# Edges of stages: a product behind the last sum, turned lower parts ahead of a split, turns into six banks

## The chip, the cores and the metric

The kernel runs on one core of one Trainium2 chip. The metric is the time of one execution on the device, in microseconds. A core has TensorE (matrix products), VectorE, ScalarE and GpSimd, each with its own instruction queue, and SyncE, whose queue issues the DMAs here. TensorE writes into PSUM, which has eight banks; products come out of it through VectorE and ScalarE.

## The reference

Two models run one after the other on x of shape 256 x 1024, float32. The first has two layers:

```
for l in range(2):
    h = rms_norm(x, attn_norm[l]);  proj = h @ w_in[l]
    mix = concat(neighborhood, differential, dilated, latent attention of proj)
    x = x + mix @ w_o[l]
    h = rms_norm(x, ffn_norm[l])
    x = x + (silu(h @ w_gate[l]) * (h @ w_up[l])) @ w_down[l]
x = rms_norm(x, final_norm)
```

The second has two layers, each a half-weighted feed-forward, a mixer and another half-weighted feed-forward, each with an RMS norm ahead of it: `x = x + 0.5 * swiglu(...)`, then `x = x + mixer(...)`, then `x = x + 0.5 * swiglu(...)`. The mixer is stick-breaking attention in its first layer and sliding-window attention in its second.

## The kernel before

**Stages.** Ten in order: layer 0's mixer, feed-forward f0, layer 1's mixer, f1, (final norm) f2, stick-breaking (sb), f3, f4, sliding window (sw), f5. Each stage begins with x in rows and needs it turned: `hT_hi` and `hT_lo` hold eight chunks of 128 columns, transposed, each as an upper part (fp32r, made by ScalarE) and a lower part (the rest, made by VectorE at L1542). TensorE makes the transposes (L646, L647) into a bank of PSUM; the class `Turned` says which bank each of the eight turns goes to. TensorE waits for a bank until the lower part that was read from it is done.

**Weights** come as some 250 tiles of up to 1 MB in the order of `plan`, through three slots of `raw`. ScalarE makes a tile's upper part (`split`, L1181) and VectorE its lower part (`split`, L1533, from `raw` minus the upper part); SP loads tile n once the lower part of tile n-3 is done (L550 to L556). Products are made in three passes each, high by high, low by high, high by low (L636 to L638), of 128 rows by 256 or 512 columns. The RMS norm's factor is applied to the products, so TensorE need not wait for it.

**At the edge of two stages** TensorE adds up the last products of the old stage, half 0 (columns 0 to 511) first; VectorE adds them to x (`add_to_x`, L1645), for half 0 and then for half 1. Between the two, TensorE turns the first two, three or four chunks of the next stage (`NEXT`: three after a feed-forward); these lie in half 0. It turns chunk 3 when it enters the new stage, makes the products of the first tile with chunks 0 and 1, turns chunks 4 to 7, and goes on with chunk 2. VectorE's and ScalarE's queues follow an order written out by hand in `feed_forward` and `column_half`: on VectorE a feed-forward ends with the last sum into x and the split of the next stage's tile 1 (L1687); the next stage begins with the turn of chunk 3, the split of its tile 2, and the turns of chunks 4 to 7 (`turns_rest`, L1561) at the place that `turns_late` gives.

**f1 to f2** is special. The final norm's weights multiply x before f2 turns it (`times_gains`, L1552 to L1559, the product at L1558 into `final_x`, which lies in `proj`), once for each half; the norm's own factor comes later, and four multiplications (L1573) then bring x to its normed form, which f2's last sums need. `turns_rest` in f2 turns chunk 3, multiplies half 1, turns chunks 4 to 7, and then makes the four multiplications, for which it waits for GpSimd's factor (L2134).

```
def turns_rest(t_):
    if t_.name == "hf2":
        turn(t_, 3)
        times_gains(1)
    for n in range(4, KC):
        turn(t_, n)
```

Of the kernel before, what the change touches and what calls it, by code (L numbers as in the profile page):

```python
# [10 lines left out]
ALU = mybir.AluOpType  # L11
# [6 lines left out]
NT = S // P  # L18
KC = D // P
# [4 lines left out]
NFG = FF // FG  # L24
# [21 lines left out]
G_ATTN, G_FFN, G_NORM2, G_MLAQ, G_MLAKV, NG = 0, 16, 32, 80, 84, 86  # L46
# [124 lines left out]
def program(nc, i, out):  # L171
    ctx = ExitStack()
    with ctx:
# [9 lines left out]
        x = sb("x", [P, NT, D])  # L183
# [130 lines left out]
        final_x = proj[:, :, 0:D]  # L314
        final_gain = proj[:, 0, D:2 * D]
        MIXERS = (0, 1, "sb", "sw")
        AFTER_OUT = (2, 3, 0, 1, 4, 5, 6, 7)

        def x_ready(stage):
            return lambda c: [(added, (stage, c // 4, 1))]  # L320

        T = {0: Turned("h0", x, lambda c: [(d_x, "x0")] if c < 4 else [(d_x_late, "x1")], [2, 3, 4, 5], gains_at=G_ATTN, cols=cols),
             1: Turned("h1", x, x_ready("f0"), [2, 3, 4, 5], gains_at=G_ATTN + KC, cols=cols),
             "sb": Turned("hsb", x, x_ready("f2"), [2, 3, 4, 5], gains_at=G_NORM2 + KC, cols=cols),
             "sw": Turned("hsw", x, x_ready("f4"), [2, 3, 4, 5], gains_at=G_NORM2 + 4 * KC, cols=cols),
             "f0": Turned("hf0", x, x_ready(0), [4, 5, 6, 7], AFTER_OUT, G_FFN, cols),
             "f1": Turned("hf1", x, x_ready(1), [4, 5, 6, 7], AFTER_OUT, G_FFN + KC, cols),
             "f2": Turned("hf2", final_x, lambda c: [(final_y, c // 4)], [2, 3, 4, 5], gains_at=G_NORM2, cols=cols),
             "f3": Turned("hf3", x, x_ready("sb"), [4, 5, 6, 7], gains_at=G_NORM2 + 2 * KC, cols=cols),
             "f4": Turned("hf4", x, x_ready("f3"), [2, 3, 4, 5], gains_at=G_NORM2 + 3 * KC, cols=cols),  # L330
             "f5": Turned("hf5", x, x_ready("sw"), [4, 5, 6, 7], gains_at=G_NORM2 + 5 * KC, cols=cols)}

        mixT = Turned("mixsb", mix, lambda c: [(mixed, ("sb", c))], list(range(8)))
# [21 lines left out]
        y_ss, y_s2, y_mean1, y_r1 = cols(4), cols(2), cols(2), cols(2)  # L355
# [170 lines left out]
        def turns_late(m, g, n, half_):  # L526

            col, width, c_to, _ = columns_of(m, g)
            c0, places = places_of(m, g, n, g == 0, T[m].order, range(width // P if c_to is not None else NT))
            at = [c0 + k for j, k in places].index(T[m].order[2]) if g == 0 and n == 0 else -1  # L530
            return at >= 0 and at // (len(places) // 2) == half_
# [10 lines left out]
        NEXT_EARLY = {0: 4, 1: 3, "sb": 3, "sw": 3, "f0": 2, "f1": 2, "f2": 3, "f3": 4, "f4": 3, "f5": 4}  # L542
# [972 lines left out]
        def vector_program(e, w):  # L1515
# [19 lines left out]
            def turn(t_, n):  # L1535
                c, b = t_.order[n], t_.banks[n]
                src, hi, lo = ps[:, b, 0:S], hT_hi[:, c, :], hT_lo[:, c, :]
                w.wait_ge(hi_turned, (t_.name, n))
                if t_.gains_at is None:
                    e.tensor_tensor(lo, src, hi.bitcast(F32), ALU.subtract).then_inc(*lo_turned.inc((t_.name, n)))  # L1540
                else:
                    e.scalar_tensor_tensor(out=lo, in0=src, scalar=gain(t_.gains_at, c), in1=hi.bitcast(F32), op0=ALU.mult,  # L1542
                                           op1=ALU.subtract).then_inc(*lo_turned.inc((t_.name, n)))
# [8 lines left out]
            def times_gains(n):  # L1552

                a = slice(512 * n, 512 * n + 512)
                w.wait_ge(added, ("f1", n, 1))
                w.wait_ge(d_rows, "final")
                for t in range(NT):
                    last = e.tensor_tensor(final_x[:, t, a], x[:, t, a], final_gain[:, a], ALU.mult)  # L1558
                last.then_inc(*final_y.inc(n))  # L1559

            def turns_rest(t_):  # L1561
                if t_.name == "hf2":
                    turn(t_, 3)
                    times_gains(1)
                for n in range(4, KC):
                    turn(t_, n)
                if t_.name == "hf2":
                    w.wait_ge(rstd, "final")
                    for n in range(2):
                        for t in range(NT):  # L1570
                            a = slice(512 * n, 512 * n + 512)
                            w.wait_ge(final_y, n)
                            e.tensor_scalar(x[:, t, a], final_x[:, t, a], y_r1[:, t:t + 1], None, ALU.mult  # L1573
                                            ).then_inc(*final_x_done.inc((n, t)))

            def column_half(m, g, n, half_):
                tile_, t_ = in_tiles[m][g][n], T[m]
                if half_ == 0:
                    if g == 0 and n == 0:
                        for q in range(NEXT_EARLY[m], 4):  # L1580
                            turn(t_, q)
                    if m == "sb":
                        split(tile_ + 2)
                if m in (0, 1):
                    split(tile_ + 2, half_)
                if turns_late(m, g, n, half_):
                    turns_rest(t_)
                if m == "sw":
                    return
                for k in ended(m, g, n, half_):  # L1590
                    col, width, c_to, scales = columns_of(m, g)
                    b, done = (2 * g + k) % 3, evacuated(m, g, k)
                    if done[0] is proj_a:
                        continue
                    if c_to is not None and g == FIRST_TURNED[m] and k == 0:
                        copy_row(t_)

                    w.wait_ge(*((used, tile_) if k == 1 else (product, (m, g, k))))
                    if c_to is not None:
                        w.wait_ge(row_done, t_.name)  # L1600
                        e.scalar_tensor_tensor(out=qkT[:, c_to + 2 * k:c_to + 2 * k + 2, :],
                                               in0=ps[:, b, :].rearrange("p (c s) -> p c s", c=2), scalar=scales[k],
                                               in1=by_row(2), op0=ALU.mult, op1=ALU.mult).then_inc(*proj_v.inc((m, g, k)))
                    else:
                        w.wait_ge(rstd, t_.name)
                        e.tensor_scalar(proj[:, k, col:col + width], ps[:, b, 0:width], t_.r[:, k:k + 1], None, ALU.mult
                                        ).then_inc(*proj_v.inc((m, g, k)))
# [40 lines left out]
            def feed_forward(k):  # L1648
                t_ = T[f"f{k}"]
                ups, downs = ff_tiles[k]  # L1650
                for g in range(NFG):
                    if g == 0:
                        for n in range(NEXT_EARLY[f"f{k}"], 3 if k == 2 else 4):
                            turn(t_, n)
                    split(ups[g][0] + 2)
                    if g == 0:
                        turns_rest(t_)
                    if (k, g) == (1, 4):
                        rotary_angles()
                    if (k, g) == (1, 6):  # L1660
                        rotary_signs()
                    if g == 1:
                        gate(k, 0)
                        multiply(k, 0)
                    if g:
                        split_product(k, g - 1)
                    split(ups[g][1] + 2)
                    if g:
                        gate(k, g)
                        multiply(k, g)  # L1670
                    if g == NFG - 1:
                        split_product(k, g)
                    if g:
                        split(downs[g - 1] + 2)
                stage = f"f{k}"
                w.wait_ge(up_scaled, k)
                for t in range(NT):
                    add_to_x(stage, 0, t, (product, (stage, "down", 0, t)), scale_of[k][:, t:t + 1])
                if NEXT[stage]:
                    to, early = NEXT[stage]  # L1680
                    if to == "f2":
                        times_gains(0)
                    for n in range(early):
                        turn(T[to], n)
                add_to_x(stage, 1, 0, (product, (stage, "down", 1, 0)), scale_of[k][:, 0:1])
                add_to_x(stage, 1, 1, (used, downs[NFG - 1]), scale_of[k][:, 1:2])
                split(downs[NFG - 1] + 2)  # L1687

# [641 lines left out]
```

## Time and profile before

| | |
|---|---|
| median of 3 runs | 1664.02 us (1663.73 to 1665.09) |
| the profiled execution | 1662.49 us |
| its span, first to last instruction | 1660.7 us |
| mean granted clock of TensorE | 0.992 |
| TensorE busy | 1613.6 us (97%) |
| VectorE busy | 938.0 us (56%) |
| ScalarE busy | 776.7 us (47%) |
| GpSimd busy | 139.4 us (8%) |
| read from HBM | 271.53 MB, 164 GB/s over the span |

A time in the profile counts from the first instruction of the span. "PE" is TensorE's matmuls, "PEld" its weight loads, "DVE" VectorE, "ACT" ScalarE, "POOL" GpSimd, "SPq" SyncE's queue. "L1533" is line 1533 of the kernel, often that of a helper that all stages call. In a timeline's row, "[4.29 <-DVE proj L1558]" says that the engine had stood idle for 4.29 us and which instruction ended that. Matmuls follow one another faster than each lasts, so the distance between their starts is what one costs.

### The profile page before, as it was taken

To read this page: it belongs to the slowest core of one execution; us is meant where nothing else is said; L and a number is where in the kernel's file an instruction comes from. 1 tells how busy PE (TensorE), PEld (TensorE's weight loads), DVE (VectorE), ACT (ScalarE), POOL (GpSimd) and SP (SyncE) were. 2 spreads that over 40 slices of the span, in tenths; PEclk is the share of its full clock that TensorE was granted. 3 is DMA by queue.
4 is the path that set the end of the run, shared out by engine and by line. 5 is a ranking of instruction groups with operands and counts; after the bars stand their busy time and mean duration, and the time that the engine had idled before them with its cause. 6 is when DMAs were issued, how large, how long until landed. Compare 5 with 4: busy or idle time off the path is not lost.

```text
span 1660.7 us, 25771 instructions
## 1 busy us (share of the span) xinstructions
PE 1613.6 (97%) x11125; PEld 1469.3 (88%) x11125; DVE 938.0 (56%) x1166; ACT 776.7 (47%) x985; POOL 139.4 (8%) x174
## 2 busy tenths in 40 slices
PE   7999999999999998999999889999999998899999
PEld 6989999988899997999998779999999997589998
DVE  4866455567565555555464545455654557665544
ACT  4555433366453444433447554443533436553442
POOL 1240000122300000100000000000000002510000
PEclk9999999999999999999999999999999999999999
DMA  7534655643355554555553316555555553255552
GB/s 276 148 122 153 190 191 178 203 150 106 126 192 176 192 190 152 165 191 178 185 172 126 127 51 203 181 190 187 178 178 179 188 183 111 77 167 188 183 190 85
DMA packets 202652, 274.33 MB, mean 165 GB/s; under 512 B 14005, under 2 KB 164619, under 8 KB 202539
## 3 DMA queue, kind: packets, MB, share of 16 engines
q1 hardware_dynamic: 202398, 272.64, 50.9%
q8 instruction: 88, 1.44, 0.4%
q14 instruction: 26, 0.21, 0.0%
q10 hardware_dynamic: 140, 0.04, 0.0%
HBM read 271.53 MB, written 1.13 MB: 164 GB/s over the span
## 4 chain that ended last, share of the span: by engine, by line
PE 90%; DVE 5%; ACT 3%; DMA 1%; issue 1%; POOL 0%; ACTq 0%; SPq 0%; DVEq 0%
PE ps L636 28%; PE ps L637 27%; PE ps L638 27%; DVE w_lo L1533 2%; PE ps L819 1%; PE ps L829 1%; DVE work L2055 1%; PE ps L849 1%; PE ps L1001 1%; DVE hT_lo L1542 1%; DVE x L1645 1%; ACT work L1448 1%; ACT w_hi L1173 0%; DMA work<-in_t_table 0%; PE ps L843 0%
## 5 line engine op out<-in xcount | busy, mean ns | idle before, releaser
L1533 DVE TENSOR_TENSOR w_lo<-raw,w_hi 128x2048 fp32r<-128x2048 f32 (+1 forms) x219 | 500.5, 2286 | 441.1 <-ACT w_hi L1181 440.2
L636 PE MATMUL ps<-hT_hi,w_hi 128*128 128x256 f32 x2432 | 694.3, 285 | 0.4 <-DVE hT_lo L1542 0.4
L637 PE MATMUL ps<-hT_lo,w_hi 128*128 128x256 f32 x2432 | 688.5, 283 | 0.0
L638 PE MATMUL ps<-hT_hi,w_lo 128*128 128x256 f32 x2432 | 688.4, 283 | 0.0
L1181 ACT ACTIVATE w_hi<-raw 128x2048 fp32r<-128x2048 f32 (+1 forms) x219 | 417.9, 1909 | 414.6 <-PE ps L638 414.6
L636 PEld LDWEIGHTS ps<-hT_hi,w_hi 128*128 128x128 f32 x2432 | 466.3, 192 | 5.2 <-issue 1.5
L637 PEld LDWEIGHTS ps<-hT_lo,w_hi 128*128 128x128 f32 x2432 | 466.4, 192 | 3.3 <-issue 0.5
L638 PEld LDWEIGHTS ps<-hT_hi,w_lo 128*128 128x128 f32 x2432 | 466.3, 192 | 0.0
L636 PE MATMUL ps<-w_hi,ffT 128*128 128x512 f32 x560 | 222.3, 397 | 0.0
L637 PE MATMUL ps<-w_lo,ffT 128*128 128x512 f32 x560 | 221.2, 395 | 0.0
L638 PE MATMUL ps<-w_hi,ffT 128*128 128x512 f32 x560 | 221.1, 395 | 0.0
L1258 ACT ACTIVATE work<-work 128x512 f32<-128x512 f32 x66 | 41.7, 632 | 193.3 <-DVE work L1619 193.3
L636 PE MATMUL ps<-w_hi,hT_hi 128*128 128x256 f32 (+2 forms) x336 | 120.3, 358 | 11.0 <-DVE hT_lo L1540 8.0
L638 PEld LDWEIGHTS ps<-w_hi,ffT 128*128 128x128 f32 x560 | 105.0, 187 | 25.5
L636 PEld LDWEIGHTS ps<-w_hi,ffT 128*128 128x128 f32 x560 | 105.2, 188 | 23.9 <-issue 1.5
L637 PEld LDWEIGHTS ps<-w_lo,ffT 128*128 128x128 f32 x560 | 105.0, 187 | 22.2
L637 PE MATMUL ps<-w_lo,hT_hi 128*128 128x256 f32 (+2 forms) x336 | 114.0, 339 | 0.0
L638 PE MATMUL ps<-w_hi,hT_lo 128*128 128x256 f32 (+2 forms) x336 | 113.6, 338 | 0.0
L1523 DVE TENSOR_TENSOR w_lo<-raw,w_hi 128x1024 fp32r<-128x1024 f32 x66 | 89.3, 1364 | 24.9 <-ACT w_hi L1173 24.5
L2137 POOL TENSOR_TENSOR small<-small 128x2 f32<-128x2 f32 x11 | 2.1, 194 | 1009.5 <-ACT junk L1199 1009.5
L636 PEld LDWEIGHTS ps<-w_hi,hT_hi 128*128 128x128 f32 x336 | 66.0, 197 | 23.1 <-issue 13.0
L1629 DVE TENSOR_TENSOR work<-work,ps 128x512 f32<-128x512 f32 x66 | 45.4, 687 | 58.7 <-PE ps L638 48.7
(199 smaller groups left out, 1315.7 us busy)
## 6 DMA issues: line engine op xcount, KB each, us to landing
raw<-in_ffn_w_gate_up SPq DMA_DIRECT2D x176, 512.0 KB, 4.8
raw<-in_ffn_w_down SPq DMA_DIRECT2D x44, 1024.0 KB, 4.9
raw<-in_w_gate SPq DMA_DIRECT2D x44, 512.0 KB, 4.0
raw<-in_w_up SPq DMA_DIRECT2D x44, 512.0 KB, 5.0
raw<-in_w_down SPq DMA_DIRECT2D x22, 1024.0 KB, 4.9
raw<-in_w_in SPq DMA_DIRECT2D x18, 1024.0 KB, 6.0
raw<-in_sb_w_in SPq DMA_DIRECT2D x12, 1024.0 KB, 5.2
raw<-in_w_o SPq DMA_DIRECT2D x16, 512.0 KB, 4.4
```

Source lines behind the costliest of these rows:

```text
L636: e.matmul(o, a_hi, b_hi, start=start, stop=False)
L637: e.matmul(o, a_hi, b_lo, start=False, stop=False)
L638: return e.matmul(o, a_lo, b_hi, start=False, stop=stop)
L819: last = e.matmul(ps[:, 4 + k, S * t:S * t + S], q[k][t], ks[k], start=True, stop=True)
L829: last = e.transpose(ps[:, b, S * c + P * t:S * c + P * t + P], probs[n % 3][:, t, k, P * c:P * c + P], ident)
L849: last = e.matmul(ps[HD * k:HD * k + HD, SUM, 0:S], v[k][c], probsT[:, n % 2, k, c, :], start=c == 0, stop=c == 1)
L1001: last = e.matmul(ps[:, b, 0:384], later, lk[:, k, :], start=False, stop=True, skip_group_check=True)
L1181: e.activation(hi, r, ACT.Copy).then_inc(*hi_split.inc(n))
L1258: e.activation(s, s, ACT.Silu).then_inc(*silu_done.inc((k, g)))
L1523: e.tensor_tensor(lo[:, k], r[:, k], hi[:, k].bitcast(F32), ALU.subtract).then_inc(*lo_split.inc(n if half_ else (n, 0)))
L1533: e.tensor_tensor(lo, r, hi.bitcast(F32), ALU.subtract).then_inc(*lo_split.inc(n))
L1629: e.tensor_tensor(acts[:, 2 + g % 2, :], acts[:, g % 2, :], ps[:, b, :], ALU.mult).then_inc(*gated.inc((k, g)))
```

## The change

It touches the banks of five `Turned` objects and the order of VectorE's queue at edges of stages. Queues of TensorE, ScalarE, SP and GpSimd keep their order.

- The turns of layer 1, sb, sw, f2 and f4 go into the banks 2, 3, 4, 5, 6, 7, 2, 3 instead of 2, 3, 4, 5 twice. The stage ahead of each is a feed-forward, whose sums lie in banks 4 to 7, of which 6 and 7 hold half 1.
- f1 to f2: the product of half 1 with the final norm's weights stands directly behind the last sum into x. The splits of f2's tile 1 and tile 2 stand behind the turns of chunks 3 to 7, and the four multiplications behind both splits.
- f4 to sw: the split of sw's tile 1 stands behind the turns of chunks 4 to 7, no longer ahead of that of chunk 3.
- sb: the split of its tile 2 stands behind the turns of chunks 4 to 7.
- Layers 0 and 1: the second half of tile 2's split stands behind those turns.

```diff
+        AFTER_DOWN = [2, 3, 4, 5, 6, 7, 2, 3]
+        TURNS_FIRST = ("sw", "f2")
-             1: Turned("h1", x, x_ready("f0"), [2, 3, 4, 5], gains_at=G_ATTN + KC, cols=cols),
+             1: Turned("h1", x, x_ready("f0"), AFTER_DOWN, gains_at=G_ATTN + KC, cols=cols),
...
             def turns_rest(t_):
-                if t_.name == "hf2":
-                    turn(t_, 3)
-                    times_gains(1)
                 for n in range(4, KC):
                     turn(t_, n)
-                if t_.name == "hf2":
-                    w.wait_ge(rstd, "final")
-                    for n in range(2):
...
+            def final_norm():
+                w.wait_ge(rstd, "final")
+                for n in range(2):
+                    for t in range(NT):
+                        a = slice(512 * n, 512 * n + 512)
+                        w.wait_ge(final_y, n)
+                        e.tensor_scalar(x[:, t, a], final_x[:, t, a], y_r1[:, t:t + 1], None, ALU.mult
+                                        ).then_inc(*final_x_done.inc((n, t)))
 
             def column_half(m, g, n, half_):
...
-                    if m == "sb":
-                        split(tile_ + 2)
+                if turns_late(m, g, n, half_):
+                    turns_rest(t_)
+                    if m in TURNS_FIRST:
+                        split(tile_ + 1)
+                if m == "sb" and half_ == (1 if (g, n) == (0, 0) else 0):
+                    split(tile_ + 2)
                 if m in (0, 1):
                     split(tile_ + 2, half_)
-                if turns_late(m, g, n, half_):
-                    turns_rest(t_)
...
                     if g == 0:
-                        for n in range(NEXT_EARLY[f"f{k}"], 3 if k == 2 else 4):
+                        for n in range(NEXT_EARLY[f"f{k}"], 4):
                             turn(t_, n)
+                        if k == 2:
+                            turns_rest(t_)
+                            split(ups[0][1])
                     split(ups[g][0] + 2)
                     if g == 0:
-                        turns_rest(t_)
+                        if k == 2:
+                            final_norm()
+                        else:
+                            turns_rest(t_)
...
                 add_to_x(stage, 1, 1, (used, downs[NFG - 1]), scale_of[k][:, 1:2])
-                split(downs[NFG - 1] + 2)
+                if k == 1:
+                    times_gains(1)
+                if NEXT[stage] and NEXT[stage][0] not in TURNS_FIRST:
+                    split(downs[NFG - 1] + 2)
```

## Rows read from the trace of the kernel before

**Rows 1.** The page: busy time of the engines, and the chain by engine.

```profile
PE 1613.6 (97%) x11125; PEld 1469.3 (88%) x11125; DVE 938.0 (56%) x1166; ACT 776.7 (47%) x985; POOL 139.4 (8%) x174
...
PE 90%; DVE 5%; ACT 3%; DMA 1%; issue 1%; POOL 0%; ACTq 0%; SPq 0%; DVEq 0%
```

**Rows 2.** TensorE's waits, whole span: us in total, times, longest.

```profile
PE ps L646 <- DVE proj L1558: 5.1, 2, 4.3
...
PE ps L646 <- DVE hT_lo L1542: 2.6, 4, 1.7
```

**Rows 3.** Timeline, VectorE, f1 to f2: start us, us, engine, line, operation.

```profile
649.45 1.40 DVE L1645 SCALAR_TENSOR_TENSOR x<-ps,small,x 128x512 f32<-128x512 f32 x2
650.80 4.49 DVE L1533 TENSOR_TENSOR w_lo<-raw,w_hi 128x2048 fp32r<-128x2048 f32 x2
...
655.60 1.28 DVE L1558 TENSOR_TENSOR proj<-x,proj 128x512 f32<-128x512 f32 x2
658.18 1.76 DVE L1542 SCALAR_TENSOR_TENSOR hT_lo<-ps,gains,hT_hi 128x256 fp32r<-128x256 f32 x4 [1.29 <-ACT hT_hi L1190]
663.76 1.68 DVE L1573 TENSOR_SCALAR x<-proj,small 128x512 f32<-128x512 f32 x4 [3.82 <-POOL small L2134]
```

**Rows 4.** Timeline, TensorE, the same edge.

```profile
656.94 0.48 PE L646 MATMUL ps<-const,proj 128*128 128x128 f32 x1 [4.29 <-DVE proj L1558]
...
658.57 0.56 PE L636 MATMUL ps<-hT_hi,w_hi 128*128 128x256 f32 x1
...
662.50 0.28 PE L636 MATMUL ps<-hT_hi,w_hi 128*128 128x256 f32 x1
...
663.21 0.28 PE L636 MATMUL ps<-hT_hi,w_hi 128*128 128x256 f32 x1
```

**Rows 5.** Windows: stretch, length, PE, PEld, DVE, ACT, POOL busy, clock, DMA, GB/s.

```profile
658.57:662.60 4.03, 4.03 (x21) 4.03 (x20) 1.37 (x4) 3.78 (x11) 0.16 (x1) 0.52 0.45 156
941.00:949.00 8.00, 3.26 (x8) 2.64 (x9) 5.17 (x7) 6.69 (x9) 0.00 (x0) 0.79 0.00 0
1374.00:1390.00 16.00, 12.95 (x108) 12.51 (x107) 12.03 (x33) 10.53 (x22) 2.87 (x6) 1.00 0.26 77
```

**Rows 6.** Timeline, ScalarE, f1 to f2.

```profile
651.00 1.93 ACT L1181 ACTIVATE w_hi<-raw 128x2048 fp32r<-128x2048 f32 x1
657.67 1.75 ACT L1190 ACTIVATE hT_hi<-ps,gains 128x256 fp32r<-128x256 f32 x4 [4.74 <-PE ps L647]
```

**Rows 7.** Timeline, ScalarE, f3 to f4.

```profile
1185.31 1.59 ACT L1190 ACTIVATE hT_hi<-ps,gains 128x256 fp32r<-128x256 f32 x4
```

**Rows 8.** Timeline, TensorE: chunk 7's transpose at the four other edges, one later wait.

```profile
335.22 0.33 PE L646 MATMUL ps<-const,x 128*128 128x128 f32 x1 [0.42 <-DVE hT_lo L1542]
...
850.88 0.33 PE L646 MATMUL ps<-const,x 128*128 128x128 f32 x1 [0.25 <-DVE hT_lo L1542]
...
1185.95 0.33 PE L646 MATMUL ps<-const,x 128*128 128x128 f32 x1 [0.24 <-DVE hT_lo L1542]
...
1376.76 0.33 PE L646 MATMUL ps<-const,x 128*128 128x128 f32 x1 [1.68 <-DVE hT_lo L1542]
...
1388.64 0.66 PE L1046 MATMUL ps<-const,proj 128*128 128x128 f32 x4 [1.37 <-DVE proj L2037]
```

**Rows 9.** The page, DMA issues: KB each, median us from issue to landing.

```profile
raw<-in_ffn_w_gate_up SPq DMA_DIRECT2D x176, 512.0 KB, 4.8
```

**Rows 10.** Timeline, VectorE, f4 to sw.

```profile
1374.02 2.29 DVE L1533 TENSOR_TENSOR w_lo<-raw,w_hi 128x2048 fp32r<-128x2048 f32 x1
...
1381.19 0.29 DVE L1992 TENSOR_TENSOR proj<-ps,small 128x128 f32<-128x128 f32 x1 [2.92 <-PE ps L638]
```

**Rows 11.** Timeline, ScalarE, f4 to sw.

```profile
1374.68 1.20 ACT L1190 ACTIVATE hT_hi<-ps,gains 128x256 fp32r<-128x256 f32 x3 [0.34 <-PE ps L647]
```

**Rows 12.** Timeline, start of layer 0: TensorE's table product, VectorE's turns of chunks 4 to 7.

```profile
20.93 1.02 PE L949 MATMUL ps<-work 32*8 32x511 f32 x2 [1.19 <-DMA work<-in_t_table]
...
20.25 1.65 DVE L1542 SCALAR_TENSOR_TENSOR hT_lo<-ps,gains,hT_hi 128x256 fp32r<-128x256 f32 x4
```

More of the change, by code:

```diff
@@ L322, in program @@
         T = {0: Turned("h0", x, lambda c: [(d_x, "x0")] if c < 4 else [(d_x_late, "x1")], [2, 3, 4, 5], gains_at=G_ATTN, cols=cols),
-             1: Turned("h1", x, x_ready("f0"), [2, 3, 4, 5], gains_at=G_ATTN + KC, cols=cols),
-             "sb": Turned("hsb", x, x_ready("f2"), [2, 3, 4, 5], gains_at=G_NORM2 + KC, cols=cols),
-             "sw": Turned("hsw", x, x_ready("f4"), [2, 3, 4, 5], gains_at=G_NORM2 + 4 * KC, cols=cols),
+             1: Turned("h1", x, x_ready("f0"), AFTER_DOWN, gains_at=G_ATTN + KC, cols=cols),
+             "sb": Turned("hsb", x, x_ready("f2"), AFTER_DOWN, gains_at=G_NORM2 + KC, cols=cols),
+             "sw": Turned("hsw", x, x_ready("f4"), AFTER_DOWN, gains_at=G_NORM2 + 4 * KC, cols=cols),
              "f0": Turned("hf0", x, x_ready(0), [4, 5, 6, 7], AFTER_OUT, G_FFN, cols),
              "f1": Turned("hf1", x, x_ready(1), [4, 5, 6, 7], AFTER_OUT, G_FFN + KC, cols),
-             "f2": Turned("hf2", final_x, lambda c: [(final_y, c // 4)], [2, 3, 4, 5], gains_at=G_NORM2, cols=cols),
+             "f2": Turned("hf2", final_x, lambda c: [(final_y, c // 4)], AFTER_DOWN, gains_at=G_NORM2, cols=cols),
              "f3": Turned("hf3", x, x_ready("sb"), [4, 5, 6, 7], gains_at=G_NORM2 + 2 * KC, cols=cols),
-             "f4": Turned("hf4", x, x_ready("f3"), [2, 3, 4, 5], gains_at=G_NORM2 + 3 * KC, cols=cols),
+             "f4": Turned("hf4", x, x_ready("f3"), AFTER_DOWN, gains_at=G_NORM2 + 3 * KC, cols=cols),
              "f5": Turned("hf5", x, x_ready("sw"), [4, 5, 6, 7], gains_at=G_NORM2 + 5 * KC, cols=cols)}
@@ L1561, in turns_rest @@
             def turns_rest(t_):
-                if t_.name == "hf2":
-                    turn(t_, 3)
-                    times_gains(1)
                 for n in range(4, KC):
                     turn(t_, n)
-                if t_.name == "hf2":
-                    w.wait_ge(rstd, "final")
-                    for n in range(2):
[L1570 to L1574, printed above, removed]
+            def final_norm():
[6 more added lines that the diff above has]
+                                        ).then_inc(*final_x_done.inc((n, t)))
             def column_half(m, g, n, half_):
```

## The prediction

> **What bounds the kernel now.** I read the page first. TensorE is busy in 97% of the span and carries 90% of the chain that ended last [rows 1], so a step of VectorE or ScalarE is worth something only where TensorE stands still for it. The second view is the list of TensorE's own waits: of its 47 us outside busy time, 5.1 us go to the product with the final norm's weights (L1558) and 2.6 us, in four waits, to lower parts of turned chunks (L1542); these are the two kinds that the diff touches [rows 2]. Third come the timelines of VectorE, ScalarE and TensorE around the five edges between stages whose banks change: f0 to layer 1 (near 335 us), f1 to f2 (645 to 663), f2 to stick-breaking (851), f3 to f4 (1186), f4 to the sliding window (1374 to 1381).
>
> **The edge f1 to f2.** VectorE's queue there reads: last sums into x until 650.85; two splits of 128x2048, 4.49 us; the turn of chunk 3; the product of the second half (two instructions, 1.28 us); the turns of chunks 4 to 7 [rows 3]. TensorE can turn chunk 4 only behind that product: it starts at 656.94 after 4.29 us of idleness [rows 4]. Then it runs slowly: the granted clock is 0.52, that is mostly the 1.2 GHz level, in the stretch to 662.6 [rows 5]. Eighteen passes of 256 columns take from 658.57 to 662.50, 0.218 us each, where the six behind them take 0.118 each (662.50 to 663.21, the first product of the second weight tile) [rows 4].
>
> The change takes both splits out from ahead of the product: its queue is sum, product, turns 3 to 7, split of tile 1, split of tile 2.
> - The product runs from 650.85 to 652.1 (its 1.28 us). TensorE needs until about 652.5 for the products with chunks 0 and 1 that it has in hand (its idleness begins 4.29 us ahead of 656.94, of which some 0.15 is the tail of the last pass). So the transposes don't wait at all. Four chunks took 1.63 us at half speed (656.94 to 658.57), so 0.8 at full: 653.3. They need six free banks; banks 6 and 7 were emptied by the last two sums, 2 and 3 by the turns of chunks 0 and 1.
> - Then 24 passes with chunks 2 and 3 at 0.12: 2.9 us, to 656.2.
> - ScalarE is unchanged in its order and now sets the pace: its split of tile 2 runs 651.00 to 652.93 and stands ahead of its turns [rows 6]. Four of its turns in a row take 1.59 us at an edge where TensorE doesn't hold them back [rows 7], so until 654.5. VectorE's lower parts trail it by 0.5 us (659.42 against 659.94 in [rows 3, 6]): 655.0. The split of tile 1, now behind them, takes 2.3 us: 657.3.
> - So TensorE starts tile 1 at 657.3, after a new wait of 1.1 us, instead of at 663.21. Gain 5.9 us. As a check: idleness of 4.3 to 4.45 us removed, 0.8 us on the transposes and 1.75 us on the 24 passes (4.64 us from 658.57 to 663.21 against 2.9), less 1.1.
>
> This takes the clock to stay at 2.4 GHz through a wait of 1.1 us. The trace has such waits, 1.68 and 1.37 us between 1374 and 1390, with a granted clock of 1.00 throughout; the low clock follows longer ones: here 4.29 us, and in the stretch 941 to 949, of which TensorE worked less than half, the mean clock is 0.79 [rows 5, 8].
>
> What is pushed back: the four multiplications by the first factor (1.68 us, 663.76 [rows 3]) go behind the split of tile 2 (done at 659.5) and read a factor that ScalarE's squares bring some 5 us sooner than before; their first reader is the end of f2. SP loads tile n+3 when the lower part of n is done, so the load of f2's tile 4 is issued at 657.4, 4.3 us later. It lands 4.8 us after issue by the median [rows 9]: 662.3. TensorE wants that tile behind three others, at 657.3 + 3 x 5.8 = 674.7; with the upper and lower split before it (1.93 and 2.29 us), it must have landed by 670.4. Spare 8 us. Cost zero, and it becomes a cost only beyond that.
>
> **The edge f4 to the sliding window.** TensorE turns chunks 4, 5 and 6 by 1375 and then waits 1.68 us with chunk 7 [rows 8]: its bank, 5, was given to chunk 3, whose lower part stands on VectorE behind the split of 1374.02 [rows 10]. Both edits remove this: six banks, and that split goes behind the turns. TensorE turns all four and goes on with chunk 2. Gain 1.68 us, if what was pushed back isn't late: ScalarE's turns start at 1374.68 [rows 11], plus 1.59, plus 0.5 for VectorE, 1376.8, plus 2.3 for the split: tile 1 ready at 1379.1. TensorE ends tile 0 now at 1376.95 + 36 passes x 0.12 = 1381.3 (VectorE sees the first half of it at 1381.19 [rows 10]); 1.68 sooner is 1379.6. Spare 0.5 us. Everything behind (head norms, squares, the wait of 1.37 us before 1388.64) starts from those products and moves with them. Bounds: 1.7 gained, or nothing if the split is late by more than it gains; I take 1.7, as the margin is positive in every term.
>
> **The three short waits.** Chunk 7 waits 0.42 us at 335.22, 0.25 at 850.88 and 0.24 at 1185.95 for the bank of chunk 3 [rows 8]. Six banks remove them: 0.9 us together, bounds 0 and 0.9. The other moves there (layer 1: half a split behind the turns; stick-breaking: the split of its third tile behind them, 2.3 us later) delay tiles that TensorE wants more than 5 us later: zero. At the start of layer 0 the turns come half a split sooner on VectorE, but TensorE waits until 20.93 for the table of the position biases, and had lower part 4 at 20.65: zero [rows 12].
>
> **The sum.** 5.9 + 1.7 + 0.9 = 8.5 us. The profiled execution took 1662.49 (span 1660.7 and 1.8 around it), so it would take 1654.0. The median of the runs, 1664.02, is 1.5 above it: 1655.5 us, 0.5% faster. A measurement of this kernel tells about 0.2% (3.3 us) from no change.
>
> **The rivals.**
> - *The clock falls all the same* (chance 0.12). The 1.1 us of waiting that is left might be enough, behind a stage that has just ended. Before, about 5.6 us ran at the lower level behind the wait, 2.8 us more than at full speed. For it: a low stretch stands exactly here. Against it: 1374 to 1390 held 3.05 us of idleness in 16 at a clock of 1.00 [rows 5]. Time: 1655.5 + 2.8 = 1658.3. The Trainium skill ("TensorE: Matmul & The Clock Gate", A second HAM failure mode: psum-queue depth-cycling) says that short idle times of TensorE between groups of matmuls, if frequent enough, can bring the clock down and up again; by that rule the result is this rival's, and the stretch of 1374 to 1390 so far speaks against it.
> - *Tile 1 of the sliding window comes late* (0.09). The split behind the turns takes the place of the bank's wait, and all 1.7 us are given back: 1657.2. For it: a margin of only 0.5 us. Against it: each term of the margin is read from a row.
> - *The product's wait stays* (0.04): the change doesn't do what it says, because something else holds chunk 4 until about 656.9. Then only 1.7 + 0.9 are gained: 1661.4, no change by a measurement. Nothing in the queues of [rows 3, 6] would do it.
> - *Slower, by late weights* (0.02). Place: f2's tile 4, whose load is issued 4.3 us later. It costs nothing until it lands later than 670.4, 13 us after issue, and to be slower by 0.2% it would have to eat the 8.5 us and 3.3 more: a landing 25 us after issue, 1667.5 or more, against 4.8 us by the median [rows 9]. The move is also repeated at two other edges, with spares as large.
> - Better than forecast (0.03): no wait for tile 1 in f2, 1654.4 or less.
>
> **How the numbers follow.** The forecast has the other 0.70. Its own range is 1653 to 1658: its bounds (0.9 us of short waits, 1.1 us of new wait), plus some 1.5 us either way because the later low-clock stretches (that between 941 and 949, for one [rows 5]) can begin earlier or later once everything is shifted by 6 to 8 us; that figure is an estimate from the 2.8 us above, half of it. The range of 8 in 10 takes in the falling clock and the late tile: 1652.5 to 1659.5. Faster by over 0.2% (below 1660.7): forecast, the first two rivals and the better case, 0.94. Within 0.2%: 0.04. Slower: 0.02.
>
> **What would show it.** Right: no wait of TensorE before L646 on L1558 near 652, the product directly behind the last sums, a granted clock of 1.00 from 650 to 665, tile 1 of f2 starting near 657.3 in the old time, no waits of L646 on L1542 at the other four edges. Wrong: a clock near 0.5 in that stretch; a wait of TensorE before L636 on L1533 above 1.5 us in f2, or any at the start of the sliding window; ScalarE waiting for a DMA behind 660.

## The result and the profile after

The changed kernel took 1660.37 us (median of 9 runs, 1658.30 to 1661.46) against 1664.02 before (now nine runs, 1662.46 to 1666.61): ratio 0.9973, 95% interval 0.9963 to 0.9984. It is faster by 3.65 us, where 8.5 were forecast. Its profiled execution took 1659.69 us (span 1657.8).

The page of the changed kernel, busy time and chain by engine, answers to [rows 1]:

```profile
PE 1612.6 (97%) x11125; PEld 1468.9 (89%) x11125; DVE 938.1 (57%) x1166; ACT 777.7 (47%) x985; POOL 144.6 (9%) x174
...
PE 89%; ACT 4%; DVE 3%; POOL 1%; DMA 1%; issue 1%; ACTq 0%; SPq 0%; DVEq 0%
```

GpSimd has appeared in the chain and is busy for 5 us more, with the same 174 instructions. TensorE's waits (us in total, times, longest), against [rows 2]:

```profile
PE ps L660 <- POOL row_diag L2175: 2.7, 2, 2.3
...
PE ps L639 <- DVE w_lo L1536: 0.9, 1, 0.9
...
PE ps L649 <- DVE proj L1561: 0.8, 1, 0.8
```

The wait for the product fell from 5.1 us to 0.8 (its first half, at 647), and all four waits of the transposes for a lower part (2.6 us) are gone. There are two new ones: 0.9 us for the split of tile 1, which the prediction has (1.1), and 2.7 us for `row_diag`, which it doesn't have. `row_diag` is GpSimd's diagonal of the norm's factor; TensorE multiplies it with ones (L660, L657 before) to get the factor as a row, in the middle of the second group's first tile.

VectorE's timeline from f1 to f2 in the changed kernel, against [rows 3]:

```profile
649.17 1.41 DVE L1648 SCALAR_TENSOR_TENSOR x<-ps,small,x 128x512 f32<-128x512 f32 x2
650.61 1.29 DVE L1561 TENSOR_TENSOR proj<-x,proj 128x512 f32<-128x512 f32 x2
651.82 0.48 DVE L1545 SCALAR_TENSOR_TENSOR hT_lo<-ps,gains,hT_hi 128x256 fp32r<-128x256 f32 x1
653.13 1.66 DVE L1545 SCALAR_TENSOR_TENSOR hT_lo<-ps,gains,hT_hi 128x256 fp32r<-128x256 f32 x4 [0.84 <-ACT hT_hi L1193]
654.71 4.48 DVE L1536 TENSOR_TENSOR w_lo<-raw,w_hi 128x2048 fp32r<-128x2048 f32 x2
660.37 1.68 DVE L1574 TENSOR_SCALAR x<-proj,small 128x512 f32<-128x512 f32 x4 [1.18 <-POOL small L2146]
662.14 2.29 DVE L1536 TENSOR_TENSOR w_lo<-raw,w_hi 128x2048 fp32r<-128x2048 f32 x1
```

TensorE's there, against [rows 4]:

```profile
657.05 0.39 PE L639 MATMUL ps<-hT_hi,w_hi 128*128 128x256 f32 x1 [0.93 <-DVE w_lo L1536]
...
668.28 0.48 PE L660 MATMUL ps<-row_diag,const 128*128 128x256 f32 x1 [2.34 <-POOL row_diag L2175]
```

The queue is the one that was forecast, and tile 1 starts at 657.05 instead of 663.21. The rows ahead are 0.28 us earlier (649.17 against 649.45), so 5.9 us are gained up to here. Eleven microseconds later 2.34 us are lost. The windows of the changed kernel (columns as in [rows 5]) show what follows the wait: full clock until 668, then a mean of 0.72 over six microseconds.

```profile
664.00:668.00 4.00, 1.94 (x17) 1.73 (x15) 2.72 (x2) 1.01 (x1) 3.82 (x4) 1.00 0.65 196
668.00:674.00 6.00, 5.72 (x33) 5.67 (x34) 2.50 (x4) 1.89 (x3) 0.42 (x2) 0.72 0.68 242
```

GpSimd's timeline in the same execution names the holder:

```profile
657.23 2.02 POOL L2149 TENSOR_TENSOR small<-small 128x2 f32<-128x2 f32 x1 [187.39 <-ACT junk L1202]
...
660.44 0.47 POOL L2149 TENSOR_TENSOR small<-small 128x2 f32<-128x2 f32 x1
...
662.18 2.81 POOL L2146 TENSOR_TENSOR small<-small 128x2 f32<-128x2 f32 x1
665.07 2.33 POOL L2167 TENSOR_TENSOR small<-small 128x2 f32<-128x2 f32 x1
667.50 0.73 POOL L2175 TENSOR_SCALAR row_diag<-const,small 128x128 f32<-128x128 f32 x2
```

All but the last work on two columns. The sum at 657.23 lies beside the split of tile 2. The power (`ALU.pow`, which makes the norm's factor) at 662.18 begins 0.04 us behind VectorE's split of 662.14 and ends 0.56 us behind its end; the same instruction takes 0.72 us where no split runs. The next, at 665.07, begins with the split of tile 4 and lasts as long. The Trainium skill ("SBUF — State Buffer", Who interferes with whom) says that a VectorE instruction with two inputs in SBUF contends with a GpSimd instruction that reads SBUF, through a shared read interface, and that the order of issue decides which of them waits. The rows above agree. In e2 below an instruction of GpSimd that was recorded 0.19 us ahead of a split was held all the same, so a start that is recorded first is not enough.

One measure serves from here on: the time from the start of f1's last two sums (649.45 before) to f2's first sum into x (842.12 before). It is 192.67 us before and 190.97 in this profile.

### The profile page after: what moved, and what is told of

Read it like the earlier page. It is cut to its first block, busy times and chain, and to the rows that moved or that the text cites. A ratio compares the mean times of both kernels' runs of the same rounds, so it can differ in the third digit from the quotient of the medians.

```text
span 1657.8 us, 25771 instructions
## 1 busy us (share of the span) xinstructions
PE 1612.6 (97%) x11125; PEld 1468.9 (89%) x11125; DVE 938.1 (57%) x1166; ACT 777.7 (47%) x985; POOL 144.6 (9%) x174
## 4 chain that ended last, share of the span: by engine, by line
PE 89%; ACT 4%; DVE 3%; POOL 1%; DMA 1%; issue 1%; ACTq 0%; SPq 0%; DVEq 0%
PE ps L639 27%; PE ps L640 27%; PE ps L641 27%; PE ps L822 1%; PE ps L832 1%; DVE w_lo L1536 1%; DVE work L2067 1%; PE ps L852 1%; ACT w_hi L1184 1%; PE ps L1004 1%; ACT work L1451 1%; ACT hT_hi L1193 1%; ACT w_hi L1176 0%; DMA work<-in_t_table 0%; PE ps L846 0%
```

## The experiments

Baselines in a table are of the kernel before, run on the same chip in the same session. The last column is the measure just named, in the profile of each.

| kernel | median us (runs) | before | ratio, 95% interval | f1's last sums to f2's first |
|---|---|---|---|---|
| changed | 1660.37 (9) | 1664.02 | 0.9963 to 0.9984 | 190.97 |
| e1 row product later | 1655.21 (6) | 1664.74 | 0.9927 to 0.9953 | 186.88 |
| e2 split in parts | 1656.94 (6) | 1664.74 | 0.9939 to 0.9965 | 189.46 |
| e3 f2 undone | 1662.38 (12) | 1664.74 | 0.9975 to 0.9993 | 191.76 |
| e4 f2 alone | 1660.24 (12) | 1664.74 | 0.9964 to 0.9981 | 186.88 |
| e5 changed again | 1655.31 (5) | 1664.56 | 0.9933 to 0.9958 | 186.90 |
| e6 before again | 1662.37 (1) | 1664.56 | | 192.57 |
| e7 VectorE waits | 1655.43 (6) | 1664.56 | 0.9928 to 0.9954 | 186.88 |
| e8 banks alone | 1662.94 (11) | 1664.56 | 0.9982 to 1.0000 | 192.57 |
| e9 GpSimd later | 1660.98 (7) | 1664.85 | 0.9964 to 0.9986 | 190.98 |
| e10 squaring moved | 1656.28 (5) | 1664.85 | 0.9936 to 0.9961 | 186.89 |
| e11 e7 and e10 | 1655.65 (5) | 1664.85 | 0.9936 to 0.9961 | 186.89 |
| e12 changed, third | 1654.57 (5) | 1664.85 | 0.9927 to 0.9955 | 186.89 |

### e1: the row product later

```diff
-                    if g == 1 and part == 0 and at == 7:
+                    if g == 1 and (part, at) == ((1, 0) if k == 2 else (0, 7)):
                         row_sums(t_)
```

> Changed kernel, with one edit: in f2, TensorE issues the row-sum product (L660, which waits for GpSimd's row_diag) behind the first passes of the second group's second tile instead of in the middle of its first, some 4.3 us later. Theory (the expected gain was eaten at that product: it waits 2.34 us for GpSimd, and the low clock that follows costs some 2 us more): no wait of TensorE for row_diag in f2, granted clock 1.00 from 665 to 676, about 4.2 us less than the changed kernel, 1656.2. Rival (the loss lies in the low-clock stretches of the later stages, and this wait only takes the place of another one): the wait goes, the time stays within 1 us of 1660.4.

1655.21 us, 9.5 less than before. No wait for `row_diag` in f2, the clock stays full, and the edge takes 186.88 us, 4.1 less than in the changed kernel's profile. That fits the theory. But the GpSimd rows of this profile have the power at 0.82 us too, without having been touched: something else had moved, and this profile doesn't test the edit against a late `row_diag`. By an estimate it would hold: TensorE asks for `row_diag` 19.9 us behind the start of f1's last sums here, and the slow chain of the first profile was done 19.1 us behind it.

### e2: the splits in parts

```diff
+                if n in (ff_tiles[2][0][0][1], *ff_tiles[2][0][1], ff_tiles[2][1][0]):
+                    for k in range(plan[n][0]):
+                        last = e.tensor_tensor(lo[:, k], r[:, k], hi[:, k].bitcast(F32), ALU.subtract)
+                    last.then_inc(*lo_split.inc(n))
+                    return
                 e.tensor_tensor(lo, r, hi.bitcast(F32), ALU.subtract).then_inc(*lo_split.inc(n))
```

> Changed kernel, with one edit: VectorE makes the lower parts of f2's tiles 1 to 4 in four instructions of 128x512 (two of 128x1024 for tile 4) instead of one of 128x2048. Theory (GpSimd's small instructions between 657 and 667 are held by VectorE's splits, which read two operands from SBUF, each until the split that runs ends): the three long ones (2.02, 2.81 and 2.33 us) fall below 1 us, row_diag is done near 665 instead of 668.2, TensorE's wait for it is gone or below 0.5 us, the clock stays at 1.00 and the time is about 1656.2. Rival (GpSimd's chain is as long as it is, and only starts too late for a TensorE that is now early): row_diag still at 668, time 1660.4 or a little more.

Both missed. Two of the three long instructions became longer (2.02 to 2.45 us, 2.81 to 3.23), the third shorter (2.33 to 1.01), and the diagonals took 1.57 us instead of 0.73, so that `row_diag` was done at 667.8, near the rival's 668, at a time well under the rival's. VectorE's splits of tiles 3 and 4 in this kernel, and GpSimd's rows:

```profile
662.04 2.48 DVE L1538 TENSOR_TENSOR w_lo<-raw,w_hi 128x512 fp32r<-128x512 f32 x4
664.89 2.36 DVE L1538 TENSOR_TENSOR w_lo<-raw,w_hi 128x1024 fp32r<-128x1024 f32 x2 [0.37 <-ACT w_hi L1184]
```
```profile
661.85 3.23 POOL L2151 TENSOR_TENSOR small<-small 128x2 f32<-128x2 f32 x1
665.16 1.01 POOL L2172 TENSOR_TENSOR small<-small 128x2 f32<-128x2 f32 x1
666.27 1.57 POOL L2180 TENSOR_SCALAR row_diag<-const,small 128x128 f32<-128x128 f32 x2
```

The power, recorded 0.19 us ahead of the first of four parts, was held through all four and ended 0.56 us behind the last. The product at 665.16 was let in between the two parts of tile 4: it ended at 666.17, when the first part had ended (666.12) and the second had begun (666.03). Why it was let in there and not between the shorter parts isn't shown. TensorE waited 2.1 us for `row_diag`. Yet the clock did not fall behind this wait:

```profile
668.00:674.00 6.00, 6.00 (x49) 5.95 (x50) 2.69 (x5) 3.07 (x3) 0.03 (x1) 1.00 0.61 235
```

So this run has the wait without the low clock. The edge takes 189.46 us, 2.6 more than in e1: 2.12 of this wait, 0.2 because tile 1, split in parts, is waited for longer (1.14 us against 0.93), and 0.3 not accounted for. The changed kernel's edge takes 1.5 more than that. Its own low clock can be read directly:

```profile
669.20:672.60 3.40, 3.40 (x19) 3.40 (x18) 1.83 (x4) 1.26 (x2) 0.00 (x0) 0.50 0.82 304
```

3.4 us at half the clock cost 1.7.

### e3 and e4: f2's part undone, and alone

e3 restores VectorE's order between f1 and f2 in the changed kernel (`TURNS_FIRST = ("sw",)`, no `times_gains(1)` behind f1's last sum, `turns_rest` as before for hf2, the four multiplications behind it). e4 puts that part alone, with its banks, into the kernel before.

> Changed kernel with VectorE's order between f1 and f2 as before the change; the six banks and the other moves stay. Theory (f2's part as it stands is worth 1.7 us net, the rest 2.6 by the steps of the prediction): TensorE waits 4.3 us for the product again, GpSimd's row_diag is in time, and the time is 1661.4 to 1662.1. Rival (f2's part is worth its 5.9 us and the loss comes from the other edges' moves): 1666.

> Kernel before with the f1 to f2 part alone (the product directly behind the last sum, the splits of tiles 1 and 2 behind the turns, the four multiplications behind both, six banks for these turns). Theory: TensorE's wait for the product falls from 4.3 us to nothing or 0.1, tile 1 starts 5.9 us earlier, a wait of 2 to 2.5 us for row_diag and a low clock come in 9 us later; gain 1.7, time 1662.3. Rival (the other moves cause the wait for row_diag): gain 5.9, time 1658.1.

e3: 1662.38, 2.4 us less than before, as the theory has it (2.6); the wait for the product is back at 4.3 us. Part of it is chance: the low clock behind that wait is shorter in this profile (a mean of 0.72 from 658 to 664, where the kernel before has 0.60 from 656 to 664), and the edge takes 0.9 us less than before for it. e4: 1660.24, 4.5 us less (interval 3.2 to 6.0), between the two. Its profile shows neither the wait for `row_diag` nor a low clock behind the edge: 186.88 us, 5.8 gained. So f2's part can bring 5.8 of its 5.9, and "row_diag comes late" is not a property of the change alone.

### e5, e6 and e12: the same kernels again

> The changed kernel itself, for a second profiled execution. In its first one GpSimd's power (L2146) started 0.04 us behind a split of VectorE and took 2.81 us; with f2's part alone it started 0.3 us ahead of it and took 0.82, TensorE didn't wait, and f2 was 4.1 us shorter. Theory (a race that an execution decides either way, by about a tenth of a microsecond): in the profile either both appear (power near 2.8, wait near 2.3) or neither (power 0.8, wait 0), never one without the other; from the sum into x at 649 to that at 842 the gain over before is 1.7 or 5.8. Rival (something in the changed kernel holds GpSimd always): the same 2.81 and 2.34 again, gain 1.7.

> The kernel before itself, for a second profiled execution. Theory (part of what the profiles show is chance of an execution): the first sum into x comes within 4 us of 136.8, the stick-breaking stage (sum at 846.8 to sum at 987.5, 140.7 us) differs by up to 2 us, the edges that no edit touches agree within 0.1. Rival (the changed kernels' longer stick-breaking stage, 142.1 to 142.5 us in three of four profiles, is caused by the change): 140.7 again.

> The changed kernel itself, third look. Its nine first runs took 1658.3 to 1661.5, its five later ones 1654.5 to 1657.2. Theory (a race): either group again, with a profile that fits: power of 2.8 us and a wait of 2.3 with about 1660, or 0.8 and none with about 1655. Rival (the race has no part in the times): a profile with a wait and a time near 1655, or the reverse.

The changed kernel, unedited, took 1655.31 in e5 and 1654.57 in e12. The experiments were run in three sessions on three chips: e1 to e4 on one, e5 to e8 on a second, e9 to e12 on a third. None of these ten runs lies above 1657.4, none of the first nine below 1658.3; only one of the nine has a profile, for the others the time alone tells which way they went. The baselines agree within 0.9 us. Both profiles show no wait for `row_diag` in f2 and an edge of 186.9 us. GpSimd in e5:

```profile
659.91 0.19 POOL L2149 TENSOR_TENSOR small<-small 128x2 f32<-128x2 f32 x1
...
661.30 0.82 POOL L2146 TENSOR_TENSOR small<-small 128x2 f32<-128x2 f32 x1
662.20 1.75 POOL L2167 TENSOR_TENSOR small<-small 128x2 f32<-128x2 f32 x1
664.05 0.73 POOL L2175 TENSOR_SCALAR row_diag<-const,small 128x128 f32<-128x128 f32 x2
```

and VectorE, the four multiplications and the split of tile 3:

```profile
659.87 1.70 DVE L1574 TENSOR_SCALAR x<-proj,small 128x512 f32<-128x512 f32 x4 [1.18 <-POOL small L2146]
661.60 2.29 DVE L1536 TENSOR_TENSOR w_lo<-raw,w_hi 128x2048 fp32r<-128x2048 f32 x1
```

Here GpSimd's sum starts 0.04 us behind VectorE's first multiplication and takes 0.19 us; in the first profile it started 0.07 behind and took 0.47. That difference of 0.3 us decides whether the power starts ahead of the split (661.30 against 661.60) or behind it (662.18 against 662.14), and so whether `row_diag` is ready 4.9 or 7.8 us after that sum began. In e5 only the product is held, by the split of tile 3, and the diagonals begin half a microsecond ahead of the split of tile 4 (664.55). In the first profile the power is held by tile 3's split, and the product by tile 4's.

e6 says how far profiles of one kernel agree. The kernel before gave the same edges within 0.1 us. The stick-breaking stage (sum at 846.78 to sum at 987.51) took 140.63 us against 140.73, which was the rival's sign. The changed kernel's three profiles have 142.08, 142.50 and 140.32 there; the third shows that the change doesn't always bring the longer ones. Whether it brings them more often stays open.

### e7: VectorE waits for row_diag

```diff
+                    if (k, g) == (2, 0):
+                        w.wait_ge(row_diagged, "hf2")
                     split(ups[g][1] + 2)
```

> Changed kernel, with one edit: in f2 VectorE waits for GpSimd's row_diag ahead of the split of tile 3, so that this split can't hold GpSimd. Theory: GpSimd's power takes 0.8 us and its product behind it well under 1, row_diag is done by 664.5 instead of 668.2, TensorE doesn't wait for it, tile 3's split ends by 666.8 while TensorE wants it at 668.6; the clock stays at 1.00; 1655 to 1656 in every run, that is 9 us less than before. Rival (GpSimd's chain is long by itself): VectorE only waits longer, tile 3 comes late, TensorE waits for it: 1660 to 1662.

1655.43 us, with single runs from 1652.95 to 1657.54. GpSimd's chain, now without a split beside it:

```profile
661.73 0.82 POOL L2148 TENSOR_TENSOR small<-small 128x2 f32<-128x2 f32 x1
662.63 0.20 POOL L2169 TENSOR_TENSOR small<-small 128x2 f32<-128x2 f32 x1
662.93 0.73 POOL L2177 TENSOR_SCALAR row_diag<-const,small 128x128 f32<-128x128 f32 x2
```

The product behind the power takes 0.20 us, where it took 2.33 and, in e5, 1.75. `row_diag` is done by 663.7. VectorE's split of tile 3 waits 1.7 us for it, and TensorE waits for neither. The unedited kernel took 1655.31 in the same session, so the run shows that the edit removes the hold and costs nothing, not yet that it gains.

### e8: the banks alone

```diff
-             1: Turned("h1", x, x_ready("f0"), [2, 3, 4, 5], gains_at=G_ATTN + KC, cols=cols),
+             1: Turned("h1", x, x_ready("f0"), [2, 3, 4, 5, 6, 7, 2, 3], gains_at=G_ATTN + KC, cols=cols),
```

and so for sb, sw, f2 and f4.

> Kernel before with the six banks alone; VectorE's order stays. By the steps of the prediction: nothing at f1 to f2 (the turns wait for the product anyway); 0.25 each at stick-breaking and f4; 0.4 at layer 1; at the sliding window half of the 1.68 us, since chunk 7 no longer waits for its bank but the products with chunk 3 then wait for its lower part behind the split. Sum 1.8, 1662.9. Rival (VectorE's order alone does it): 1664.7, no change.

1662.94 against 1664.56: 1.6 us less, with an interval from 3.0 less to no change. The profile, edge by edge, is in the table further down: nothing at layer 1 and at stick-breaking, where 0.4 and 0.25 were expected, 0.4 at f4, 0.9 at the sliding window.

### e9, e10 and e11: GpSimd later, and its squaring earlier

```diff
                     w.wait_ge(squared, (t_.name, 1, 1))
+                    e.tensor_tensor(y_mean, y_r1, y_r1, ALU.mult)
+                    e.tensor_tensor(y_r, y_r1, y_r1, ALU.mult)
                     sum_squares(t_.ss, t_.s2, t_.name)
```

is e9. e10 moves the line of `y_rr` ahead of that wait instead, and e11 has it with e7's edit.

> Changed kernel, with one edit: GpSimd makes two more small products (results not used, about 0.27 us each) in f2's norm, ahead of its sum of squares, so its power starts about 0.25 us behind the start of VectorE's split of tile 3 instead of 0.3 us ahead of it. Theory (the order of these two decides): GpSimd's power takes 2.5 to 2.8 us, row_diag is done 4 us later than without the edit, TensorE waits 2 to 2.6 us for it, and the time is 1658 to 1660.5 in all rounds, like the changed kernel's first nine runs. Rival (the wait of the first profile had another cause): half a microsecond more on GpSimd, which TensorE doesn't see; 1655.3, like the changed kernel's last five runs.

> Changed kernel, with one edit: GpSimd squares the final norm's factor ahead of its wait for f2's squares, not behind, so its chain is one instruction (0.3 us) shorter. Theory: power starts 0.5 to 0.6 us ahead of the split and is never held; no wait for row_diag; 1655.3 in all rounds. Rival (GpSimd can be held however early it is): some rounds near 1660.

> The changed kernel with the edits of both e7_wait_row and e10_pool_earlier: the version that should beat both kernels whichever way the race goes. 1655.3, no wait of TensorE for row_diag in f2; not faster than e7_wait_row, since neither edit is on TensorE's path once the wait is gone.

e9 brings the slow outcome back on the very chip where the unedited kernel took 1654.57: 1660.98 us, a wait of 2.3 us for `row_diag`, the low clock behind it, 190.98 us for the edge. The instruction that was held was another than expected. The power, behind it, took 0.70:

```profile
662.25 2.24 POOL L2143 TENSOR_SCALAR small<-small 128x2 f32<-128x2 f32 x1
664.58 0.70 POOL L2146 TENSOR_TENSOR small<-small 128x2 f32<-128x2 f32 x1
665.36 2.07 POOL L2169 TENSOR_TENSOR small<-small 128x2 f32<-128x2 f32 x1
```

An instruction is held at each of the splits of tiles 3 and 4, and the time is the same whichever it is. e10: 1656.28, no wait in f2, but the margin did not grow. The squaring and the sum both stand behind the final norm's factor, so the edit only swapped them; the chain was no shorter, and the power started 1.40 us behind the first of the two, as in e5 (1.39), and again 0.3 us ahead of the split (663.64 against 663.94). e11: 1655.65. e1, e7, e10 and e11 can't be told apart, nor from e5 and e12. All beat the kernel before by 8.6 to 10.3 us. By what the rows show, e7's wait and e1's later product should take away the race, the one for VectorE, the other for TensorE. Neither was run in a session in which the unedited kernel is seen to go the slow way, so that they cure it is argued and not shown.

## Why the prediction was wrong

The measured 1660.37 lies above the range, 1652.5 to 1659.5. Edge by edge, in microseconds gained on the profile before (differences of the sums into x at either end):

| edge | forecast | changed | e5 | banks alone |
|---|---|---|---|---|
| f0 to layer 1 | 0.42 | 0.89 | 0.89 | 0.00 |
| f1 to f2 | 5.9 | 1.70 | 5.77 | 0.10 |
| f2 to stick-breaking | 0.25 | 0.01 | 0.01 | 0.02 |
| f3 to f4 | 0.24 | 0.40 | 0.40 | 0.40 |
| f4 to sliding window | 1.68 | 1.85 | 1.96 | 0.93 |

(At stick-breaking the difference is taken to the split at 862.50, ahead of the low clock further on.)

**The step that failed** is "what is pushed back" at f1 to f2. It followed VectorE's own work and the loads, and priced both at nothing, rightly: no load came late. It said that GpSimd's factor comes 5 us sooner, and never asked what GpSimd does afterwards. (The chain began 5.2 us sooner, the factor came 3.4 sooner, since the sum ahead of it took 2.02 us beside the split of tile 2.) The split of tile 2 was moved beside the start of GpSimd's chain of small instructions, those of tiles 3 and 4 now meet its end, and TensorE, 5.9 us ahead of its old time, now asks for the end of that chain at 666 instead of 671.85. From its first sum to its diagonals the chain takes 8.1 us before and in e5, and 11.0 in the first profile. Before, it ended about 1.3 us ahead of TensorE. Now it ends 0.5 us ahead, or 2.3 late, by a race. The price was in the trace before: one such product of two columns had taken 2.16 us at 667.52, beside a split at 667.34.

```profile
667.34 2.29 DVE L1533 TENSOR_TENSOR w_lo<-raw,w_hi 128x2048 fp32r<-128x2048 f32 x1 [1.90 <-ACT w_hi L1181]
```
```profile
667.52 2.16 POOL L2155 TENSOR_TENSOR small<-small 128x2 f32<-128x2 f32 x1
669.78 0.73 POOL L2163 TENSOR_SCALAR row_diag<-const,small 128x128 f32<-128x128 f32 x2
```
```profile
671.85 0.60 PE L657 MATMUL ps<-row_diag,const 128*128 128x256 f32 x2
```

The slow outcome costs 4.1 us (190.97 less 186.90): 2.34 of waiting and 1.7 of low clock. Where the race goes well, in e5 and e12, the kernel takes 1655.31 and 1654.57, and the forecast was 1655.5. As far as GpSimd goes that is luck: the chain ends 0.5 us ahead of TensorE, by a race that 0.3 us decides, and the prediction had not looked at it.

**The gain at f1 to f2 without that**: 5.9 forecast; 5.77 to 5.79 in seven profiles. The terms too: product at 650.61, directly behind the sums; new wait for tile 1 of 0.93 against 1.1.

**The clock.** The forecast, that it stays full through the wait of 1.1 us, held: 14 us from 651 to 665 at 1.00. So the rival "the clock falls all the same", which gave that wait as its cause, was wrong. The clock fell later, behind the wait of 2.34 us that the prediction didn't have. The nearest of the listed times, 1661.4, belongs to the rival "the product's wait stays", and that wait was gone.

```profile
651.00:665.00 14.00, 13.07 (x110) 12.87 (x109) 11.32 (x14) 12.61 (x23) 7.16 (x8) 1.00 0.44 151
```

**The sliding window.** 1.85 against 1.68, and the margin was about as small as forecast (0.5): the split of tile 1 behind the turns ends at 1378.01, and TensorE begins tile 1 at 1378.41, without having waited. VectorE takes the first half of tile 0 at 1378.25:

```profile
1374.16 1.66 DVE L1545 SCALAR_TENSOR_TENSOR hT_lo<-ps,gains,hT_hi 128x256 fp32r<-128x256 f32 x4 [0.32 <-ACT hT_hi L1193]
1375.73 2.28 DVE L1536 TENSOR_TENSOR w_lo<-raw,w_hi 128x2048 fp32r<-128x2048 f32 x1
1378.25 0.29 DVE L2004 TENSOR_TENSOR proj<-ps,small 128x128 f32<-128x128 f32 x1 [0.23 <-PE ps L641]
```

e8 shows that the banks alone bring half of it (0.93); the other half comes with VectorE's order. The order alone was not run.

**The short waits.** Forecast 0.9 together; got 1.3. Two single steps missed. At layer 1, the half split behind the turns was priced at zero; e8 gains nothing there from banks alone, so the 0.89 needs that move. In e8 the wait for the bank is gone, and TensorE waits instead for the lower part of chunk 4, which stands behind the half split:

```profile
339.59 0.43 PE L636 MATMUL ps<-w_hi,hT_hi 128*128 128x416 f32 x1 [0.69 <-DVE hT_lo L1542]
```

And at stick-breaking the 0.25 us was spent on the row product again. GpSimd's diagonals are held by VectorE's split of tile 3 (both of the changed kernel):

```profile
854.22 2.83 POOL L2175 TENSOR_SCALAR row_diag<-const,small 128x128 f32<-128x128 f32 x2
```
```profile
857.11 0.70 PE L660 MATMUL ps<-row_diag,const 128*128 128x256 f32 x2 [0.34 <-POOL row_diag L2175]
```

e8 has the same, with 0.27 us. It is the failed step once more, in small. Here too the trace before had the held diagonals: they were done at 859.06, and TensorE's product started at 859.11, so there was no room for it to come sooner.

**The rest of the sum**: the start of the kernel and the low clock in stick-breaking. The first sum into x comes between 136.79 and 141.01 in the profiles. The latest is e4's, whose start is that of the kernel before, so it isn't an edit that moves it. From 20 to 30 us the mean clock is 1.00 in the seven profiles in which that sum comes by 137.5, and 0.66 to 0.83 in the seven others. The stick-breaking stage takes 140.3 to 142.5. Between them they account for most of the 3 to 5 us between runs of one kernel; the range had 1.5 for them. In the changed kernel's first profile they take back 1.9 of the 4.9 us that the five edges gain.

**What stays open**: why the first nine runs, by their times, went one way and the ten later ones the other. Nine and ten alike don't look like a choice that each execution makes by itself. Whether the chip, the placement of the program or something else sets those hundredths of a microsecond wasn't tried.

## What to carry to other kernels

When a step is moved, list what runs beside its new place on every engine that shares something with it, not only what queues behind it; small instructions on GpSimd beside long two-operand instructions of VectorE took as long as those here. When TensorE is made earlier, look at every value it asks for in the next 20 us, and at how much earlier that one is. And measure a kernel in more than one session before believing a difference of 0.3%: this one had two values, 5 us apart, with identical code.

## What was not expected of the hardware

- GpSimd's instructions on 128x2 took 0.19 to 0.82 us where no split held them, and 1.75 to 3.23 beside VectorE's whole splits or the one in four parts. Cutting a split into four did not let GpSimd in; between the two parts of another it was let in (1.01 us).
- The order of the recorded starts doesn't settle who is held. The power was not held when it started 0.30 us ahead of a split (e5) and was when it started 0.19 ahead (e2).
- A wait of 2.1 us (e2) left the clock at 1.00, and one of 2.34 us, in the same place, was followed by 3.4 us at 0.50 (the changed kernel's first profile; e9 the same).
- Removing a short wait gained more than the wait: 0.40 us for 0.24 at f4, in every profile that has the six banks there. The idle time is counted from the modelled end of the last transpose, which lies 0.27 us behind its start, while undisturbed transposes start 0.11 us apart. Across that wait the starts lie 0.52 us apart (1185.43 and 1185.95), so 0.41 are lost.
